# The odd output projection: tiles 4 to 15 in pairs, with seven block products for eight

## The diff under test

The weight of the odd output is seen as 2x2 blocks of 512x512, and a pair of tiles as 2x2 blocks of 128 tokens by 512. Four sums of weight blocks (T1 to T4) are made piece by piece by GpSimd in the even output stage, from tile 2 to tile 9, and stored; four sums of operand blocks (S1 to S4) are made by VectorE for each pair. A pair then takes seven block products M1 to M7 of 12 matmuls each, and seven sums of them (U2, U3, U4, C11, C12, C22, C21) out of PSUM give its two result tiles. Tiles 0 to 3 stay as they were; in their stage the four summed blocks (1 MB each) are loaded, and split by ScalarE and VectorE. The loops of the odd output, and those of SyncE and GpSimd in the even output, are written out instead of being loops on the chip. In the last pair the order is M1, M6, M7, M5, M4, M3, M2, so that tile 15 is finished first, and tile 14 by halves.

```diff
--- before
+++ after
...
+    st.w_sums = dram("w_sums", [D, D])
...
+        PIECES, PN = KD, BANK // 2
+        B11, B12, B22, B21 = range(4)
+        piece0, piece1 = low.take("piece0", [P, 4, PN]), low.take("piece1", [P, 1, PN])
+        piece2 = high.take("piece2", [P, 3, PN])
+        pieces = [[piece0[:, i, :] for i in range(4)], [piece1[:, 0, :]] + [piece2[:, i, :] for i in range(3)]]
+        piece_in = [sem(f"piece_in{i}") for i in range(2)]
+        piece_sum = sem("piece_sum")
+        piece_stored = [sem(f"piece_stored{i}") for i in range(2)]
+
+        def piece_of(w, i, b):
+
+            rows, columns = ((0, 0), (0, 1), (1, 1), (1, 0))[b]
+            r, c = (rows * KD // 2 + i // 2) * P, columns * BANK + i % 2 * PN
+            return w[r:r + P, c:c + PN]
 
...
+            def load_piece(i):
+                if i >= 2:
+                    sp.wait_ge(piece_stored[i % 2], 64 * (i // 2))
+                for b in (B12, B22, B11, B21):
+                    sp.dma_start(pieces[i % 2][b], piece_of(w_next, i, b)).then_inc(piece_in[i % 2], 16)
+
+            def store_piece(i):
+                sp.wait_ge(piece_sum, 4 * i + 4)
+                for b in range(4):
+                    sp.dma_start(piece_of(st.w_sums, i, b), pieces[i % 2][b]).then_inc(piece_stored[i % 2], 16)
+
...
+                if 3 <= t < PIECES + 3:
+                    store_piece(t - 3)
+                if 1 <= t < PIECES + 1:
+                    load_piece(t - 1)
...
+                if 2 <= t < PIECES + 2:
+                    sum_piece(t - 2)
+
+            def sum_piece(i):
+                a, b, c, d = pieces[i % 2]
+                pool.wait_ge(piece_in[i % 2], 64 * (i // 2) + 64)
+                pool.tensor_tensor(c, c, b, ALU.subtract).then_inc(piece_sum, 1)
+                pool.wait_ge(piece_sum, 4 * i + 1)
+                pool.tensor_tensor(b, b, a, ALU.subtract).then_inc(piece_sum, 1)
+                pool.wait_ge(piece_sum, 4 * i + 2)
+                pool.tensor_tensor(a, a, c, ALU.add).then_inc(piece_sum, 1)
+                pool.wait_ge(piece_sum, 4 * i + 3)
+                pool.tensor_tensor(d, d, a, ALU.subtract).then_inc(piece_sum, 1)
+
+            for t in range(NT):
+                tile(t, t % 2, t // 2, t == 0, min(3, NT - 1 - t))
 
...
+    o.m_lo_raw = o.m_lo
+    o.m_t2 = st.gate[0][:].rearrange("p (k t) -> p k t", t=P)
+    o.m1 = at("m1_o", soon.u1 + 8 * D, (P, BANK))
...
+        HK, HN = KD // 2, BANK
+        PLAIN = 4
+        FIRST, LAST = PLAIN // 2, NT // 2 - 1
+        X, Y, PB, Z = [ps_a[:, i * BANK:(i + 1) * BANK] for i in range(4)]
+        M1, M2, M3, M4, M5, M6, M7 = range(7)
+        A11, A12, S2, S1, S3, S4, A22 = range(7)
+        U2, U3, U4, C11, C12, C21, C22 = range(7)
...
+        def order(q):
+
+            return (M1, M6, M5, M7, M2, M3, M4) if q < LAST else (M1, M6, M7, M5, M4, M3, M2)
+
+        def sums(q):
+
+            return (U2, U3, U4, C11, C12, C22, C21) if q < LAST else (U2, U3, U4, C22, C21, C12, C11)
...
+            load_g(2)
+            for i in (T2, T1, T3, T4):
+                rows, columns = t_at[i]
+                sp.dma_start(quarter(t_raw, *t_at[i]), st.w_sums[rows * HK * P:(rows + 1) * HK * P, columns * HN:(columns + 1) * HN]
+                             .rearrange("(k p) n -> p k n", p=P)).then_inc(t_in[i], 16)
+            load_v(4)
...
+            for q in pairs:
+                n = q + 1
+                act.wait_ge(part_done, parts(q, M1))
+                if q > FIRST:
+                    act.wait_ge(c_step, combined(q - 1, C11))
+                act.activation(o.m1[:], X, ACT.Copy).then_inc(m1_kept, 1)
+                if n <= LAST:
+                    activate(2 * n, 2 * q - 1 if q > FIRST else 2 * q)
+                if q > FIRST:
+                    act.wait_ge(n_turned, min(2 * n, NT - 1) + 1 if n <= LAST else NT)
+                    square(2 * q - 1, res[1][:], c_step, combined(q - 1, C21), nt[:])
+                if n <= LAST:
+                    activate(2 * n + 1, 2 * q)
+                    operand_hi(n, A11)
+                    operand_hi(n, A12)
+                    act.wait_ge(m_done, 2 * n + 2)
+                if q == LAST:
+                    break
+                act.wait_ge(c_step, combined(q, C11))
+                square(2 * q, res[0][:], c_step, combined(q, C12))
+                if n <= LAST:
+                    for a in (S2, S1, S3, S4, A22):
+                        operand_hi(n, a)
...
+            for q in pairs:
+                n = q + 1
+                if q > FIRST:
+                    add(2 * q - 2)
+                    rstd(2 * q - 1)
+                if n <= LAST:
+                    deviation(2 * n + 1)
+                    multiply(2 * n)
+                if n < LAST:
+                    deviation(2 * n + 2)
+                if q > FIRST:
+                    add(2 * q - 1)
+                if n <= LAST:
+                    multiply(2 * n + 1)
+                    rstd(2 * q)
...
+            def operand_sum(q, a):
+                one, two = place(2 * q), place(2 * q + 1)
+                first, last = slice(0, HK), slice(HK, KD)
+                n = 4 * (q - FIRST)
+                home_free(dve, q, a)
+                if a == S1:
+                    dve.wait_ge(m_done, 2 * q + 2)
+                    ins = dve.tensor_tensor(op_raw[S1], two[:, first, :], two[:, last, :], ALU.add)
+                elif a == S2:
+                    dve.wait_ge(s_sum, n + 1)
+                    ins = dve.tensor_tensor(op_raw[S2], op_raw[S1], one[:, first, :], ALU.subtract)
+                elif a == S4:
+                    dve.wait_ge(s_sum, n + 2)
+                    ins = dve.tensor_tensor(op_raw[S4], one[:, last, :], op_raw[S2], ALU.subtract)
+                else:
+                    ins = dve.tensor_tensor(op_raw[S3], one[:, first, :], two[:, first, :], ALU.subtract)
+                ins.then_inc(s_sum, 1)
+
+            def combine(q, c):
+                done = combined(q, c)
+                u2, u3 = yn[:, 0:HN], yn[:, HN:D]
+                left = [one[:, 0:HN] for one in res]
+                right = [one[:, HN:D] for one in res]
+                if c == U2:
+                    dve.wait_ge(part_done, parts(q, M6))
+                    dve.wait_ge(m1_kept, q - FIRST + 1)
+                    if q == FIRST:
+                        dve.wait_ge(res_done, PLAIN)
+                    ins = dve.tensor_tensor(u2, o.m1[:], Y, ALU.add)
+                elif c == U3:
+                    dve.wait_ge(part_done, parts(q, M7))
+                    dve.wait_ge(c_step, combined(q, U2))
+                    ins = dve.tensor_tensor(u3, u2, Z, ALU.add)
+                elif c == U4:
+                    dve.wait_ge(part_done, parts(q, M5))
+                    dve.wait_ge(c_step, combined(q, U2))
+                    dve.wait_ge(res_stored[0], 16 * q)
+                    ins = dve.tensor_tensor(right[0], u2, PB, ALU.add)
+                elif c == C11:
+                    dve.wait_ge(part_done, parts(q, M2))
+                    ins = dve.tensor_tensor(left[0], o.m1[:], X, ALU.add)
+                elif c == C12:
+                    dve.wait_ge(part_done, parts(q, M3))
+                    dve.wait_ge(c_step, combined(q, U4))
+                    ins = dve.tensor_tensor(right[0], right[0], Y, ALU.add)
+                elif c == C22:
+                    dve.wait_ge(part_done, parts(q, M5))
+                    dve.wait_ge(c_step, combined(q, U3))
+                    dve.wait_ge(res_stored[1], 16 * q)
+                    ins = dve.tensor_tensor(right[1], u3, PB, ALU.add)
+                else:
+                    dve.wait_ge(part_done, parts(q, M4))
+                    dve.wait_ge(c_step, combined(q, U3))
+                    dve.wait_ge(res_stored[1], 16 * q)
+                    ins = dve.tensor_tensor(left[1], u3, Z, ALU.add)
+                ins.then_inc(c_step, 1)
...
+            for q in pairs:
+                n = q + 1
+                combine(q, U2)
+                if n <= LAST:
+                    moments(2 * n + 1)
+                operand_lo(q, S4)
+                operand_lo(q, A22)
+                if n <= LAST:
+                    normed(2 * n + 1)
+                if q > FIRST:
+                    scaled(2 * q - 1)
+                else:
+                    weight_lo(T4)
+                combine(q, U3)
+                if n < LAST:
+                    moments(2 * n + 2)
+                combine(q, U4)
+                if q == LAST:
+                    break
+                operand_lo(n, A11)
+                combine(q, C11)
+                if n < LAST:
+                    normed(2 * n + 2)
+                operand_lo(n, A12)
+                combine(q, C12)
+                for a in (S1, S2, S4):
+                    operand_sum(n, a)
+                operand_lo(n, S2)
+                scaled(2 * q)
+                operand_sum(n, S3)
+                operand_lo(n, S1)
```

(293 more changed lines are left out.)

220 lines of the change are left out of this document (156 added, 64 removed).

## What the kernel has to compute

```python
def _odd_mixer(h, w_in, b_in, dw_w, dw_b, ln_g, ln_b, w_out):
    z = h @ w_in + b_in
    a, b, g = _split(z, (CONV_WIDTH, CONV_WIDTH, CONV_WIDTH))
    u = a * jax.nn.sigmoid(b)
    u = lax.conv_general_dilated(u, dw_w[:, None, :], window_strides=(1,), ...) + dw_b
    u = jax.nn.silu(_layernorm(u, ln_g, ln_b))
    return (u * jax.nn.silu(g)) @ w_out

def reference(...):
    ...
        y = _odd_mixer(h, ...)
        x = x + gate[:, None, :] * _rmsnorm(y, post_g[layer])
    return x
```

## The kernel as it stood

| What | Value |
| --- | --- |
| Median of three executions | 2300.8 us (2300.1 to 2302.66) |
| The profiled execution: its own time, its span | 2304.44 us, 2302.6 us |
| TensorE busy over the span | 97% |
| Odd output, 2100 to 2200 us, busy of 100 us | PE 99.94, DVE 42.63, ACT 43.37, POOL 47.89; DMA share 0.54 |
| Even output, 1430 to 1480 us, busy of 50 us | PE 50.00, DVE 10.03, ACT 28.19, POOL 15.54; DMA share 0.35 |
| First and last matmul of the odd output start | 2093.8 us, 2294.15 us |
| VectorE, a 128x512 subtraction that reads PSUM (attention, L1812) | 689 ns |

### Its profile

One profiled execution on the slowest core, in us unless ns is written; L12 is line 12 of the kernel. 1 busy time (PEld: TensorE's weight loads), 2 busy tenths in 40 slices (PEclk: granted clock), 3 DMA queues, 4 the chain that ended last, 5 costly groups with the idle time before them and its releaser, 6 DMA issues. The chain is left out here.

```text
span 2302.6 us, 31028 instructions
## 1 busy us (share of the span) xinstructions
PE 2239.2 (97%) x11266; PEld 1882.6 (82%) x11266; DVE 1376.1 (60%) x2103; ACT 1130.4 (49%) x2120; POOL 877.2 (38%) x676
## 2 busy tenths in 40 slices
PE   6999999999998999999999989999999999999998
PEld 5888888898897788888888878887888888888887
DVE  8333336343445777767677641116999999994443
ACT  5555534222223555555555545556555566654433
POOL 4222222231222111101101023232899999992454
PEclk9999998999999999999999999999999999999999
DMA  8533324434444122222121333331111211145553
GB/s 306 183 137 137 137 78 146 161 135 144 141 141 142 51 67 67 65 69 65 33 83 33 99 113 119 127 119 38 46 55 42 68 56 42 64 167 156 165 166 108
DMA packets 151873, 245.80 MB, mean 107 GB/s; under 512 B 9028, under 2 KB 95428, under 8 KB 147398
## 3 DMA queue, kind: packets, MB, share of 16 engines
q1 hardware_dynamic: 146564, 235.31, 31.1%
q10 hardware_dynamic: 5186, 8.88, 1.0%
HBM read 157.91 MB, written 86.25 MB: 106 GB/s over the span
## 5 line engine op out<-in xcount | busy, mean ns | idle before, releaser
L2451 POOL TENSOR_TENSOR conv_g<-conv_g,product 128x1024 f32<-128x1024 f32 x160 | 384.9, 2407 | 34.3 <-ACT product L2500 24.6
L2595 DVE SCALAR_TENSOR_TENSOR ps_b<-u,cols,ps_b 128x1024 f32<-128x1024 f32 x304 | 391.7, 1288 | 9.2
L2711 PE MATMUL ps_a<-ho_hi,wp_lo 128*128 128x512 f32 x768 | 300.7, 392 | 5.7 <-DVE h_left L2651 5.7
L2713 PE MATMUL ps_a<-ho_hi,wp_hi 128*128 128x512 f32 x768 | 300.2, 391 | 0.0
L2712 PE MATMUL ps_a<-h_left,wp_hi 128*128 128x512 f32 x768 | 300.2, 391 | 0.0
L2500 ACT ACTIVATE product<-u,cols 128x1024 f32<-128x1024 f32 x160 | 183.3, 1151 | 169.5 <-POOL conv_g L2451 168.2
L1812 DVE TENSOR_TENSOR pt_lo<-ps_pt,pt_hi 128x512 fp32r<-128x512 f32 x256 | 176.1, 689 | 135.8 <-ACT pt_hi L1707 133.7
L1707 ACT ACTIVATE pt_hi<-ps_pt 128x512 fp32r<-128x512 f32 x256 | 154.1, 603 | 203.4 <-PE ps_pt L1899 202.4
L1802 DVE TENSOR_REDUCE mx<-ps_s 128x1 f32<-128x512 f32 x248 | 168.2, 684 | 34.6 <-PE ps_s L1891 32.9
L1700 ACT ACTIVATE probs<-ps_s,bias 128x512 f32<-128x512 f32 x248 | 168.7, 700 | 17.7 <-DVE bias L1808 9.4
L2711 PEld LDWEIGHTS ps_a<-ho_hi,wp_lo 128*128 128x128 f32 x768 | 145.0, 189 | 37.2 <-DVE h_left L2651 7.3
(11 more groups left out here) (454 smaller groups left out, 5416.9 us busy)
## 6 DMA issues: line engine op xcount, KB each, us to landing
scratch_ret_pack<-pack SPq DMA_DIRECT2D x14, 1280.0 KB, 5.4
pack<-scratch_ret_pack SPq DMA_DIRECT2D x14, 1280.0 KB, 6.5
ada<-in_ada_w_dram SPq DMA_DIRECT2D x16, 768.0 KB, 6.0
wp_raw<-in_od_w_in_dram SPq DMA_DIRECT2D x24, 512.0 KB, 3.9
xt<-in_x_dram SPq DMA_DIRECT2D x16, 512.0 KB, 6.4
mix_e<-scratch_mix SPq DMA_DIRECT2D x16, 512.0 KB, 4.4
x_e<-in_x_dram SPq DMA_DIRECT2D x16, 512.0 KB, 4.9
scratch_x<-mod_acc SPq DMA_DIRECT2D x16, 512.0 KB, 3.0
```

The costliest lines, as they stand in the source:

```text
L2451: pool.tensor_tensor(half(conv_g, h), half(conv_g, h), product[adds(c, i, h) % 2][:], ALU.add).then_inc(added, 1)
L2595: dve.scalar_tensor_tensor(acc[h], units(c, k, h), params(c, k), acc[h], ALU.mult, ALU.add).then_inc(tap, 1)
L2711: pe.matmul(dst, lo[:, k, :], h_hi[:, k, t], start=k == 0, stop=False)
L2713: mm = pe.matmul(dst, hi[:, k, :], h_hi[:, k, t], start=False, stop=k == KD - 1)
```

## On the chip

The edit hardly moved the run time (+0.45%).

With the change the kernel takes 2308.56 us (median of six, 2304.39 to 2311.91), against 2299.57 us before in the same comparison: ratio 1.0045, interval 1.0035 to 1.0055. It is slower, where 2290 us was forecast.

The account below looks back on a forecast made before the run. TensorE was taken as the limit, busy all the time from 2100 to 2270 us. Saving 16.3 us, less 4.5 us given back in the pairs and 1 us at the end, left 10.8 us, hence 2290 us, range 2285 to 2296 us.

Parts of the forecast that it names:

- TensorE saves 72 matmuls, 16.3 us at most: Odd output: twelve tiles in pairs take 84 matmuls a pair instead of 96, 0.227 us each, saving at most 16.3 us.
- the prediction gave back 4.5 us: Odd output: pairs of 23.3 to 23.7 us return some 4.5 us of the 16.3 us over five pairs.
- VectorE's work of 20 us fits into a pair of 22.6 us: Odd-output pair: norms and scalings 8.0 us, splits and operand sums 7.0, result sums 4.8; fits with little slack.
- the loop through VectorE and GpSimd: Odd-output pairs: normalised tile, turn, activation, GpSimd's 2.4 us product, three operand sums, split; GpSimd waits for a later tile's moments.
- a wait of 0.8 us for the second norm: Odd-output pairs: a pair's second norm comes about 0.8 us late for its turn, so a pair takes 23.3 to 23.7 us.
- The first pair runs like the others: First odd-output pair: no loss of its own was counted; a pair was put at 23.3 to 23.7 us.
- The last pair costs nothing extra: Last odd-output pair: no wait of its own was counted, only about 1 us at the end.
- The end costs 1 us: Behind the last matmul: one more sum (0.7 us) and a second half scaling, about 1 us.
- The second half scaling that the prediction counted: Behind the last matmul: counted as added work, within the end's about 1 us.
- The even output pays nothing; the weight sums arrive in time: Even output: GpSimd gets about 3 us more a tile, with just enough room before the next turn; nothing counted.
- The first four tiles keep their pace: Odd output's first four tiles: four weight-sum splits (some 2.3 us each) fit VectorE's idle time; 4 MB arrive over half-idle queues.
- The case named against the forecast: VectorE's strict order makes a pair 25.3 us; late weight sums or even-output GpSimd work add a few us: 2304 us.

## Afterwards

### Why the prediction was wrong

**The main cause.** The change made each pair depend on a chain of VectorE operations between SBUF tiles, and those are held while GpSimd works on SBUF. With the change a split of 512 columns that meets GpSimd's residual addition takes 2.89 us instead of 0.68 us, and a scaling that meets GpSimd's product 2.12 us instead of 1.28 us. In a middle pair this makes VectorE busy for 22.4 us instead of 19.0, and with 2.6 us of waits of its own the pair takes 25.05 us, instead of the 22.6 us of its TensorE work and against 25.3 us for two tiles before. Two runs show it. With GpSimd's residual addition cut to one column, which leaves the residual out of most of tiles 4 to 13, a pair took 23.22 us and the kernel 2299.4 us instead of about 2308.6. With all the work kept, and only one split and one sum of operand blocks moved ahead of the scaling, so that sums out of PSUM meet the addition, a pair took 24.07 us and the kernel 2302.5 us. The cut addition also takes work from GpSimd's queue, but VectorE's idle time in a pair stayed (2.75 us; 2.62 us with the change), and the pair got shorter by 1.8 us where VectorE's busy time fell by 2.0 us. Without that addition the odd output got 10.5 us of its lost 23.9 us back; 2.7 us of them are matmuls at half the clock that no longer followed the last pair's wait. Most of the rest, 8 us, was lost in the first pair, where a square sum stood in a queue on ScalarE.

The Trainium skill, in "SBUF — State Buffer", section "Who interferes with whom", states that a VectorE instruction with two SBUF inputs contends with a GpSimd instruction that reads SBUF, that the pair of ports which they share is an exclusive lock, with the order of issue deciding who is blocked, and that a VectorE instruction with at most one SBUF input, outside the 2-port modes, does not contend. The trace agrees: 2.89 us against 0.68 us with two SBUF inputs, and 0.68 us for sums with one input in PSUM inside the same addition.

Point by point:

- *TensorE saves 72 matmuls, 16.3 us at most.* Right: a pair without waits took 22.7 us. But the stretch from first to last matmul grew from 200.2 us to 207.8 us, so 23.9 us were lost there, where the prediction gave back 4.5 us.
- *VectorE's work of 20 us fits into a pair of 22.6 us.* This is the step that failed. The work was counted well: without the holding VectorE is busy 19.0 us in a middle pair. But I priced each operation by rows in which it never met GpSimd, and the 3.4 us a pair of being held were put at nothing, without a reason. The change also moved the scaling from a PSUM source to an SBUF one (1.284 us on average before, 1.62 us with the change, over ten of them), and the splits between SBUF tiles went from one of 1024 columns a tile to seven of 512 a pair. I had the loop through VectorE and GpSimd in view and a wait of 0.8 us for the second norm; it was 0.5 us. The wait of TensorE that I had not seen, 1.2 us for a result sum standing behind the held split, was the larger.
- *The first pair runs like the others.* Wrong by 8 us: its first turn-to-turn time was 29.9 us against 22.7 us for the next. Tile 3's square sum stood behind the high parts of four operands and of a weight block on ScalarE, so it began 8 us after tile 3's last matmul; the scaling, the residual and the next norm followed late, and a few matmuls ran at half clock. With the square sum first the first pair took 23.8 us and the kernel 2304.5 us.
- *The last pair costs nothing extra.* Wrong by about 6 us. It has no turns to fill its time, and its reordered third product needs the split that VectorE makes last: 3.41 us of waiting, then 13 matmuls at half the clock, 2.7 us. Of the wait, 2.2 us are a held split ahead of it: with the residual addition over one column it was 1.22 us, and no slow matmuls followed.
- *The end costs 1 us.* It was 2.1 us. The last store's issue comes 6.4 us after the last matmul's start (2298.1 to 2304.5) instead of 4.9 (2294.0 to 2298.9): one more sum (0.8 us), one more small GpSimd instruction (0.3 us), and a last addition on VectorE of 1.56 us instead of 1.20, which meets GpSimd's of 1.70 us. The second half scaling that the prediction counted was there before. The rest is the store itself, 4.3 us to the end of the span instead of 3.7.
- *The even output pays nothing; the weight sums arrive in time.* Right: TensorE is busy all of 1400 to 1480 us with GpSimd at 41.6 us instead of 23.3 us, and no wait for a loaded weight block shows.
- *The first four tiles keep their pace.* Nearly: one wait of 0.66 us for a normalised tile, 0.8 us lost.
- The case named against the forecast was a pair as long as two tiles by VectorE's strict order, and a few us more for late weight sums or the even output, 2304 us. It was near what happened in size: middle pairs of 25.05 us. The cause was the holding and not the order alone, and the few us more came from the first and last pair. The chance of a slower kernel, 0.03, was far too low, because VectorE's 20 us were compared with the pair's 22.6 us as work alone.

The losses as the trace with the change has them: first pair 8.3 us, middle pairs 6.2, last pair 6.8, a wait ahead of the pairs 0.8, which is 22.1 of the 23.9 us; the rest is spread over matmuls that follow each other a little slower than 0.227 us.

### What to carry to other kernels

When a change moves work to VectorE, count its slack after adding, for each operation with two SBUF inputs, the GpSimd operation that it can meet (here up to 2.2 us each); put the ones that read PSUM where GpSimd works, and check what a move from a PSUM source to an SBUF one does to an operation that was free before. A saving inside a loop is paid back first at its edges: look at what stands ahead of the last result of the old form on every engine, since a wait of 3.4 us on TensorE here cost another 2.7 us at half the clock.

### What the runs showed that I had not expected

- The held operation's time counts as busy. VectorE showed 44.75 us busy of 50, and in one pair (2200 to 2225 us) 3.4 us of that was waiting: 2.2 us in one split, 0.84 us in one scaling and 0.36 us in another split. Its busy share looked like too much work and was partly this.
- GpSimd is held too. Beside VectorE's split of a 128x2048 weight block (2.28 us from 2130.78 us) a GpSimd product that began at the same time took 4.53 us instead of 2.4 us:

```profile
2130.78 2.28 DVE L3204 TENSOR_TENSOR t_last_lo<-t_last,t_last_hi 128x2048 fp32r<-128x2048 f32 x1
2130.78 4.53 POOL L3097 TENSOR_TENSOR m_t<-act_t,gt 128x1024 f32<-128x1024 f32 x1 [1.29 <-ACT act_t L2991]
```

- A short wait of TensorE can cost as much again. Behind the 3.41 us wait of the last pair 13 matmuls followed each other at 0.43 us. At the same place with VectorE's and ScalarE's order both changed, a wait of 2.39 us was followed by two matmuls at full pace and then by some eight at 0.43 us (granted clock 0.53 from 2273.0 to 2276.4 us). With VectorE's order alone changed, a wait of 2.41 us there was followed by none (granted clock 1.00 from 2276.1 to 2280.0 us). So of the 6 us that this order won, 2.7 us in the last pair were a clock that did not fall, and no run here shows what decides that. The Trainium skill, in "TensorE: Matmul & The Clock Gate", Part 1, gives 2.4 GHz and 1.2 GHz as the busy and the throttled rate; the rows agree, with a granted clock of 0.50 from 2282 to 2287 us.
